# A two-layer hybrid trunk: tables, branch and first gather of the expert stage rearranged

### What does this kernel compute?

```python
def swiglu(x, w1, w3, w2):
    return (jax.nn.silu(x @ w1) * (x @ w3)) @ w2

def moe_swiglu(x, w_router, w1, w3, w2):          # w1, w3: 8 x 1024 x 3584, w2: 8 x 3584 x 1024
    logits = jnp.einsum('bsd,de->bse', x, w_router).astype(jnp.float32)
    top_v, top_i = lax.top_k(logits, TOP_K)       # TOP_K = 2
    top_p = jax.nn.softmax(top_v, axis=-1)
    gates = jnp.sum(jax.nn.one_hot(top_i, N_EXPERTS, dtype=jnp.float32) * top_p[..., None], axis=-2)
    out = jnp.zeros_like(x)
    for e in range(N_EXPERTS):
        out = out + gates[..., e:e + 1].astype(x.dtype) * swiglu(x, w1[e], w3[e], w2[e])
    return out

xn = rmsnorm(h, norm_ffn[1]); h = h + moe_swiglu(xn, ...); return rmsnorm(h, norm_final)
```

### What does the change do?

Six `extra_pass(q)` in chunks 7 to 12 of pass 0 become one `extra_passes()` in chunk 7, over all q at once. The count of extra passes is read before the loop of passes 3 to 7; the work behind the last pass stands as `final(total)` in both arms of the branch, the arm without extra passes first. There, the last scatter goes by token blocks, its squares are summed by halves, and the last split of unused rows is gone. The gather of pass 0 goes by halves into two banks, each scaled and split by itself. The weight pairs that pass 0 skipped are counted out, so a fifth unit is split ahead of the gather; the counts go to another bank.

```diff
-            def passes(eng, body, total_of):
+            def passes(eng, body, total_of, final):
 
                 def alike(a, b):
                     return a > 0 and [KINDS[max(a - 1, 0)], KINDS[a], (KINDS + "L")[a + 1]] == [
@@ -1878,23 +1883,24 @@
                     e = p + 1
                     while e < EXPERTS and alike(p, e):
                         e += 1
+                    if e == EXPERTS:
+                        eng.wait_ge(S["table_ready"], 2)
+                        total = total_of()
                     if e - p > 1:
                         with eng.Fori(p, e) as r:
                             body(r)
                     else:
                         body(p)
                     p = e
-                eng.wait_ge(S["table_ready"], 2)
-                total = total_of()
-                with eng.If(total > EXPERTS):
+                with eng.If(total < EXPERTS + 1):
+                    final(total)
+                with eng.Else():
                     with eng.Fori(EXPERTS, PASSES) as r:
                         with eng.If(r < total):
                             body(r)
                         with eng.Else():
                             eng.nop()
-                with eng.Else():
-                    eng.nop()
-                return total
+                    final(total)
 
...
-                total = passes(sp, body, lambda: load_total(sp))
-                past = sp.value_load(table_i[0:1, bass.ds(total, 1)], min_val=0, max_val=EXPERTS - 1)
-                for place in SKIPPED:
-                    wait_free(total, place)
-                    load(past, place)
-                sp.dma_start(gain_row, norm_final).then_inc(G["con_loaded"], 16)
-                for t in range(TT):
-                    sp.wait_ge(S["xs_ready"], TT + t + 1)
-                    sp.dma_start(out[t * P:(t + 1) * P, :], xs[:, t, :]).then_inc(G["out_stored"], 16)
-                sp.wait_ge(G["out_stored"], TT * 16)
+                def final(total):
+                    past = sp.value_load(table_i[0:1, bass.ds(total, 1)], min_val=0, max_val=EXPERTS - 1)
+                    for place in SKIPPED:
+                        wait_free(total, place)
+                        load(past, place)
+                    sp.dma_start(gain_row, norm_final).then_inc(G["con_loaded"], 16)
+                    for t in range(TT):
+                        sp.wait_ge(S["xs_ready"], TT + t + 1)
+                        sp.dma_start(out[t * P:(t + 1) * P, :], xs[:, t, :]).then_inc(G["out_stored"], 16)
+                    sp.wait_ge(G["out_stored"], TT * 16)
+
+                passes(sp, body, lambda: load_total(sp), final)
...
+                def gather_first():
+
+                    pe.wait_ge(S["sel_ready"], 1)
+                    for f in range(2):
+                        for k in range(4):
+                            for t in range(TT):
+                                last = pe.matmul(psum[6 + f][:, k * LIGHT:(k + 1) * LIGHT],
+                                                 h[:, t, (4 * f + k) * P:(4 * f + k + 1) * P], sel[:, t, 0:LIGHT],
+                                                 start=(t == 0), stop=(t == TT - 1))
+                        last.then_inc(S["gather_psum"], 1)
...
+                            if first(p) and c == 0 and i == 0 and j == 0 and k % 4 == 0:
+                                pe.wait_ge(S["xsel_lo_ready"], k // 4 + 1)
...
+                def final(total):
+                    turn(-1, total)
+                    for c in (-2, -1):
+                        down(c, total, end=True)
+                    pe.wait_ge(S["y_ready"], total * 2)
+                    pe.wait_ge(S["selT_ready"], total)
+                    for t in range(TT):
+                        for m in range(2):
+                            pe.matmul(last_bank(t, m), selgT[:, t * P:(t + 1) * P],
+                                      yexp[:, m * 512:(m + 1) * 512], start=True, stop=True
+                                      ).then_inc(S["scat_psum"], 1)
+
+                passes(pe, body, lambda: load_total(pe), final)
...
-                    split = [(p - 1, a) for a in places if not first(p) and not is_native(p - 1, at_place(a))]
-                    split += [(p, a) for a in places if not is_native(p, at_place(a)) and a < place]
-                    if len(split) >= PAIRS and not (first(p) and split[-PAIRS][1] in SKIPPED) and not (
-                            end and c == -1):
+                    split = [(p - 1, a) for a in places if not first(p) and not is_native(p - 1, at_place(a))
+                             and not (first(p - 1) and a in SKIPPED)]
+                    split += [(p, a) for a in places if not is_native(p, at_place(a)) and a < place
+                              and not (first(p) and a in SKIPPED)]
+                    if len(split) >= PAIRS and not (end and c == -1):
...
                 act.wait_ge(S["rt_arg"], 1)
                 act.activation(em, dm, ACT.Exp).then_inc(S["rt_exp"], 1)
+                hi(0, 2, 0)
...
+                def xsel_hi_first():
+                    for f in range(2):
+                        act.wait_ge(S["xsel_ready"], f + 1)
+                        act.activation(x_st[0][:, 4 * f:4 * f + 4, 0:LIGHT], xsel[:, 4 * f:4 * f + 4, 0:LIGHT],
+                                       ACT.Copy).then_inc(S["xsel_hi_ready"], 1)
...
-                total = passes(act, body, lambda: load_total(act))
-                taken(-1, total)
-                xsel_hi(total, False)
...
+                def final(total):
+                    taken(-1, total)
+                    for c in (-2, -1):
+                        finish(c, total, end=True)
+                    act.wait_ge(S["unit_done"], total * n)
+                    act.activation(yexp[:, 0:512], psum[4][:, :], ACT.Copy).then_inc(S["y_ready"], 1)
+                    for t in range(TT):
+                        for m in range(2):
+                            act.wait_ge(S["scat_taken"], total * 4 + (2 * t + m - 1))
+                            act.activation(xraw.rearrange("p k s -> p (k s)")[:, DM + m * 512:DM + (m + 1) * 512],
+                                           h[:, t, m * 512:(m + 1) * 512], ACT.Square, scale=DM ** -0.5,
+                                           accum_out=ss[:, 2 * t + m:2 * t + m + 1]).then_inc(S["sumsq_ready"], 1)
+                            act.wait_ge(S["sumsq_ready"], 4 * TT + 2 * t + m + 1)
+
+                passes(act, body, lambda: load_total(act), final)
...
-                    pool.wait_ge(S["sumsq_ready"], 4 * TT + t + 1)
-                    o.step(pool.tensor_scalar(rtmp[:, t:t + 1], ss[:, t:t + 1], 1.0, 1e-6, ALU.mult, ALU.add))
+                    pool.wait_ge(S["sumsq_ready"], 4 * TT + 2 * t + 1)
+                    o.step(pool.tensor_scalar(rtmp[:, t:t + 1], ss[:, 2 * t:2 * t + 1], 1.0, 1e-6, ALU.mult, ALU.add))
+                    pool.wait_ge(S["sumsq_ready"], 4 * TT + 2 * t + 2)
+                    o.step(pool.tensor_tensor(rtmp[:, t:t + 1], rtmp[:, t:t + 1], ss[:, 2 * t + 1:2 * t + 2], ALU.add))
                     o.run(pool.tensor_tensor(rstd[:, t:t + 1], rtmp[:, t:t + 1], con[:, C_HALF:C_HALF + 1],
...
+                def xsel_gain_first(f):
+                    dve.wait_ge(S["gather_psum"], f + 1)
+                    dve.tensor_tensor(xsel[:, 4 * f:4 * f + 4, 0:LIGHT],
+                                      psum[6 + f][:, 0:4 * LIGHT].rearrange("p (k s) -> p k s", s=LIGHT),
+                                      gain[:, 4 * f:4 * f + 4].unsqueeze(2).to_broadcast([P, 4, LIGHT]),
+                                      ALU.mult).then_inc(S["xsel_ready"], 1)
+
+                def xsel_lo_first(f):
+                    cut = (slice(None), slice(4 * f, 4 * f + 4))
+                    dve.wait_ge(S["xsel_ready"], f + 1)
+                    dve.wait_ge(S["xsel_hi_ready"], f + 1)
+                    dve.tensor_tensor(x_st[0][cut][:, :, LIGHT:2 * LIGHT], xsel[cut][:, :, 0:LIGHT],
+                                      x_st[0][cut][:, :, 0:LIGHT].bitcast(F32), ALU.subtract
+                                      ).then_inc(S["xsel_lo_ready"], 1)
...
-                select_x(0, is_heavy(0))
+                select_x(0, False)
                 lo(0, 1, 0)
-                xsel_gain(0, is_heavy(0))
-                xsel_lo(0, is_heavy(0))
+                xsel_gain_first(0)
+                xsel_lo_first(0)
+                xsel_gain_first(1)
+                xsel_lo_first(1)
...
-                def extra_pass(q):
-                    o.step(dve.scalar_tensor_tensor(sq3, pos, float(q), over, ALU.is_equal, ALU.mult))
-                    both = sq3.unsqueeze(1).to_broadcast([P, TT, NB3])
-                    o.run(dve.tensor_tensor(b8(t3), b8(sq3), eidx.unsqueeze(1).to_broadcast([P, BLOCKS, EXPERTS]),
-                                            ALU.mult))
-                    p3 = pick3.rearrange("p (t b) -> p t b", t=TT)
```

(147 more changed lines are left out.)

4 lines of the change are left out of this document (2 added, 2 removed).

### What does the profiler show before the change?

How to read it: one execution, slowest core, us unless ns; L and a number is a source line. 1 busy time by engine, 2 the same in 40 slices (tenths; PEclk the granted TensorE clock), 3 DMA queues, 4 the chain that set the end, 5 groups by cost and what they waited for, 6 DMA issues and landing times.

```text
span 1954.7 us, 34464 instructions
## 1 busy us (share of the span) xinstructions
PE 1830.0 (94%) x13336; PEld 1704.2 (87%) x13336; DVE 1533.6 (78%) x1912; ACT 1174.1 (60%) x1408; POOL 43.0 (2%) x35
## 2 busy tenths in 40 slices
PE   7889989989998889999998989999999999999997
PEld 7889979989998889988998879988888888988885
DVE  7875576855556886467768989899999999999996
ACT  4634456334443543445546766687888878887874
POOL 0010100000000010000000000000000000000000
PEclk9899999989999989999998999999999999999999
DMA  6336334555543335433575989899999999999994
GB/s 244 130 108 201 107 128 142 162 216 181 184 169 107 120 130 161 157 114 114 179 269 222 390 329 365 335 384 388 410 398 413 407 412 411 394 421 393 412 395 186
DMA packets 104902, 507.69 MB, mean 260 GB/s; under 512 B 16080, under 2 KB 32720, under 8 KB 57552
## 3 DMA queue, kind: packets, MB, share of 16 engines
q1 hardware_dynamic: 97392, 502.54, 67.1%
q10 hardware_dynamic: 7392, 3.54, 0.7%
HBM read 502.63 MB, written 3.41 MB: 259 GB/s over the span
## 4 chain that ended last, share of the span: by engine, by line
PE 32%; DVE 14%; issue 5%; ACT 1%; DVEq 0%; POOL 0%; POOLq 0%; ACTq 0%
PE banks_all L2067 15%; DVE wm_lo L2373 9%; PE banks_all L2112 5%; PE banks_all L2082 3%; PE banks_all L2097 2%; PE banks_all L2030 2%; PE banks_all L805 1%; PE banks_all L549 1%; PE banks_all L2042 1%; PE banks_all L784 1%; DVE w_lo L1148 1%; DVE acts L2385 1%; DVE work_c L1453 0%; DVE hm L2402 0%; DVE work_c L1455 0%
## 5 line engine op out<-in xcount | busy, mean ns | idle before, releaser
L2373 DVE TENSOR_TENSOR wm_lo<-ring,wm_hi 128x2048 fp32r<-128x2048 f32 x322 | 729.7, 2285 | 4.0 <-ACT wm_hi L2174 3.7
L2174 ACT ACTIVATE wm_hi<-ring 128x2048 fp32r<-128x2048 f32 x322 | 604.8, 1910 | 10.8 <-DMA ring<-moe_units 8.1
L1148 DVE TENSOR_TENSOR w_lo<-raw,w_hi 128x1024 fp32r<-128x1024 f32 x208 | 257.3, 1249 | 123.1 <-ACT w_hi L838 121.5
L2067 PE MATMUL banks_all<-wm_hi,xm 128*128 128x256 f32 x2016 | 291.9, 291 | 21.7 <-DVE xm L2357 21.7
L2067 PEld LDWEIGHTS banks_all<-wm_hi,xm 128*128 128x128 f32 x2016 | 268.1, 195 | 42.8 <-ACT wm_hi L2174 16.4
L838 ACT ACTIVATE w_hi<-raw 128x1024 fp32r<-128x1024 f32 x208 | 216.6, 1055 | 108.7 <-PE banks_all L784 35.0
L2067 PE MATMUL banks_all<-wm_lo,xm 128*128 128x256 f32 x1792 | 258.5, 288 | 11.1 <-DVE wm_lo L2373 10.8
L2067 PEld LDWEIGHTS banks_all<-wm_lo,xm 128*128 128x128 f32 x1792 | 234.8, 195 | 16.2 <-DVE wm_lo L2373 15.5
L549 PE MATMUL banks_all<-x_hi,w_hi 128*128 128x256 f32 x1088 | 164.1, 295 | 8.6 <-ACT w_hi L838 7.6
L549 PE MATMUL banks_all<-x_hi,w_lo 128*128 128x256 f32 x1088 | 154.1, 285 | 8.3 <-DVE w_lo L1148 8.3
L549 PE MATMUL banks_all<-x_lo,w_hi 128*128 128x256 f32 x1088 | 156.2, 287 | 1.2 <-DVE x_lo L423 1.2
(11 more groups left out here) (374 smaller groups left out, 2362.8 us busy)
## 6 DMA issues: line engine op xcount, KB each, us to landing
ring<-moe_units SPq DMA_DIRECT2D x336, 1024.0 KB, 8.1
raw<-mix_units SPq DMA_DIRECT2D x208, 512.0 KB, 3.9
work_c<-dense_units SPq DMA_DIRECT2D x16, 1024.0 KB, 4.8
raw<-dense_units SPq DMA_DIRECT2D x12, 1024.0 KB, 4.8
dcv<-dense_units SPq DMA_DIRECT2D x5, 1024.0 KB, 4.7
h<-x SPq DMA_DIRECT2D x2, 512.0 KB, 4.2
gates<-cdiag SPq DMA_DIRECT2D x2, 512.0 KB, 8.2
flat_u<-work_e ACTq DMA_DIRECT2D x2, 512.0 KB
```

Of the source, the lines that this page charges most:

```text
L1148: o.run(dve.tensor_tensor(w_lo[pair_of(u)][cut], raw[u % MIX_SLOTS][cut], w_hi[pair_of(u)][cut].bitcast(F32), ALU.subtract), S["unit_lo"])
L2067: last = pe.matmul(out, x_st[a][:, k, :], w[b][:, k, :], start=(j == 0 and k == 0), stop=(j == len(products) - 1 and k == KD - 1))
L2174: act.activation(pair_at(p, place)[0], slot_at(place), ACT.Copy).then_inc(S["unit_hi"], 1)
L2373: dve.tensor_tensor(b, slot_at(place), a.bitcast(F32), ALU.subtract).then_inc(S["unit_lo"], 1)
```

### How fast was the old version?

| | before |
|---|---|
| median of 3 runs | 1956.44 us |
| profiled execution, own time | 1956.59 us |
| its span | 1954.7 us |
| TensorE busy | 1830.0 us (94%) |
| VectorE busy | 1533.6 us (78%) |
| ScalarE busy | 1174.1 us (60%) |
| DMA mean | 260 GB/s |
| VectorE, low parts of expert units (L2373) | 322 x 2285 ns |

### Faster or slower?

New time over old: 0.9946, so faster.

| | before | after |
|---|---|---|
| median | 1956.44 us (5 runs, 1955.36 to 1957.24) | 1945.62 us (5 runs, 1944.28 to 1946.92) |
| ratio | | 0.9946, 95% interval 0.9931 to 0.9960 |
| span of the profiled execution | 1954.7 us | 1944.4 us |
| TensorE busy | 1830.0 us | 1825.0 us |
| VectorE busy, instructions | 1533.6 us, 1912 | 1527.1 us, 1864 |

The kernel is faster by 10.8 us; 8.2 us were forecast.

A forecast was written before the change was run, and what follows sets the result against it. VectorE was taken to bound pass 0 (busy 29.28 of 30 us), and TensorE the stretch that follows. The terms 4 + 1 + 3.2 + 1 - 1 = 8.2 us gave 1948.2 us, range 1944.0 to 1953.5.

The forecast's parts named there:

- Tables at once: Pass 0, VectorE: six extra-pass tables taking 9.6 us become about 3.2 us of operations; 4 us counted as gain.
- The limit that was to eat 2.4 us of it: Pass 0: of some 6.4 us saved, TensorE at about 7.8 us per chunk and nearly full DMA engines leave 4 us.
- Gather by halves: Pass 0: half of the scaling and of both splits, each about 0.7 us, hides under the gather's second half: 1 us.
- Early fifth split: Ahead of the gather of pass 0: ScalarE's work, which isn't the limit, so it gains 0.
- The end: Count and branch after the last loop: TensorE goes on at once and an unused split of rows disappears, 3.2 us.
- Squares by halves: Kernel's end: with the first token block early, it ends about 1 us sooner than the serial squares.
- SyncE's jump behind its last wait: Kernel's end: SyncE now jumps over the other branch after its last wait, costing 1 us.

### Why the prediction came out right, and which of its terms were off

The kernel got faster by 10.8 us (ratio 0.9946, 0.9931 to 0.9960), 10.3 us in the profile, and the main cause, with 4.8 of these, is VectorE's time in pass 0 of the experts. There the six computations of the tables for extra passes, 1.6 us each, stood in the chain of waits of a stretch in which VectorE was busy 29.28 of 30 us. With them back and all else changed, pass 1 began 113.31 us after the rows of pass 0 were ready, against 108.51 us with the tables at once and 113.30 us in the kernel before; the kernel took 1952.1 us, 5.5 us more than a kernel on the same chip with the tables at once and only the count of extra passes read late. The second cause, at the end, is a jump over the code of the extra passes that TensorE no longer makes: 2.7 us came there, and with the jump put back alone 2.35 of them went again.

- **Tables at once, forecast 4 us: 4.8 us.** The estimate for the eleven operations (3.2 us) met 3.1 us. The cost of a small operation is mostly fixed: 0.18 us for 16 columns, 0.31 us for 144. The Trainium skill, "VectorE: DVE Perf Modes", section "The TRN2 errata — SBUF-src ops pay a fixed extra latency per instruction", says that a single large operation pays that latency once and many small ones pay it each time; the trace agrees (ten small operations for a sixth of the tables took 1.6 us, eleven larger ones for all of them 3.1 us).
- **The limit that was to eat 2.4 us of it** (TensorE at 7.8 us for a chunk, and the DMA engines) was set too tight. Of the 6.6 us that VectorE lost in work (9.7 less 3.1), 4.8 came through and 1.8 did not: VectorE now waited 2.3 us for ScalarE's results, behind TensorE's products, where it had waited 0.3 us, and TensorE was the chain from 1107 to 1134 us. No row gives 7.8 us: TensorE was busy 98.86 us in the stretch of 108.51, 7.1 us for each of 14 chunks. With the tables left out altogether another 2.24 of 3.1 us came through; only in that kernel were TensorE (30.00 of 30 us) and the DMA engines (417 GB/s, share 1.01) both full. The argument "394 GB/s at a share of 0.98 cannot give much more" failed: the same stretch later moved 400 to 417 GB/s.
- **Gather by halves, forecast 1 us:** 0.75 us against the kernel before by the timeline, and 0.90 us when the gather alone was made whole again; in that run it reached pass 1 undiminished. The profile shows 1.87 us there because the gather itself took 6.20 us in place of 6.79 and began 0.53 us earlier, 1.1 us in all, and that is luck as far as the runs show. The length of the gather follows TensorE's granted clock, which is full at its start and falls to half within it: 6.71 to 6.79 us at a mean of 0.53, in two kernels with the gather whole and in one with it in halves, and 6.04 to 6.34 us at 0.57 to 0.60 in five with halves. The start lay between 1029.5 and 1031.1 us in all eight kernels; new ahead of it is only ScalarE's early fifth high part, and the kernel without that began latest, at 1031.1 us, but one with it began at 1030.95.
- **Early fifth split, forecast 0:** 0. With it undone the stretch to pass 1 took 108.49 us, against 108.51.
- **The end, forecast 3.2 us for TensorE's stop and the unused split:** 2.7 us. The cause is the jump over the large arm of the branch, the one with the extra passes: with that arm first and jumped over, as before, TensorE stood 2.86 us again although the count had been read early, and with the count read late but the usual arm first neither TensorE nor VectorE stopped. The size was off because a stop isn't all loss: without it TensorE reached the next product 3.36 us sooner, but then waited 0.93 and 0.94 us for VectorE's low parts, and the piece behind took 7.90 us in place of 7.22. The prediction named the count and the branch together; the reading of the count ahead gave nothing where the usual arm comes first. Behind the stop the granted clock was 0.79 before and 0.76 with the old order, with a piece at 1.2 GHz, and 1.00 without a stop; that cost no time here, as VectorE's low parts and not the products set the pace. The Trainium skill, "Runtime: NRT & Kernel Launch", section "Instruction fetch mechanics", says that a taken branch to instructions outside the small window already fetched must wait for their fetch; the trace agrees as far as it shows an engine idle for 2.86 us with nothing to wait for.
- **Squares by halves, forecast 1 us:** 1.29 us by the timeline, from the copy of the outputs to the last scaling (8.67 to 7.38 us). It wasn't tried alone, and the scatter by token blocks is in the same number.
- **SyncE's jump behind its last wait, forecast 1 us lost:** 0.77 us lost in the profile, and with the old order of the arms 0.81 us came back. The order was changed on all engines at once, so that it is SyncE's jump is argued.

Together the profile gives 0.53 + 1.34 + 4.79 + 0.44 + 2.68 + 1.29 - 0.77 = 10.3 us. The 2.1 us over the forecast are 0.8 from the tables, about 1.1 from an earlier and faster gather that the change doesn't explain, and 0.2 from terms that missed in either direction and nearly cancelled (the end -0.5, the gather by halves -0.25, the squares and SyncE +0.5, passes 1 to 7 +0.4). What remains open: why the stretch up to the gather was shorter, where in the gather the clock falls and whether the change moved that, and why the kernel with the six tables back took 5.5 us more than the one with the count read late on the same chip, where the stretches of pass 0 give 4.8; its passes 1 to 7 took 0.8 us longer (777.74 against 776.91 us), but the other kernels with all else changed, which have the same code there, also differ (775.39 to 776.91 us).

### What carries over to other kernels?

In a stretch where one engine is busy 98% of the time, take small bookkeeping off that engine first: count its operations, not their columns, and do all cases in one operation with a broadcast. Don't write off the rest as lost because the next engine looks nearly full: with the DMA engines at a share of 0.98, pass 0 still got 4% shorter, and 6% with the tables left out. Of a stop on one engine, subtract what that engine will then wait for others: 3.36 us sooner was worth 2.7. Where a rare case needs much code behind a branch, put the usual arm directly behind the test, and look at what the last engine to finish must then jump over.

### What did the runs show of the hardware?

- A jump over the large arm stopped TensorE for 2.86 us, VectorE in the same kernel not at all, and, as is argued from the end of the span, SyncE behind its last wait for about 0.8 us. In the kernel before, with the count read right ahead of the jump, VectorE stood 3.95 us, of which about 1.5 are a wait for ScalarE that the other kernels have too.
- Behind a stop of TensorE of 2.86 and 3.19 us the granted clock was 0.76 and 0.79 over the next 7 to 8 us, with a piece at 1.2 GHz in it, against 1.00 at 2.4 GHz without a stop.
- The same 32 small products of the gather took 6.04 us at a mean granted clock of 0.60 and 6.79 us at 0.53.
- The share of the DMA engines reads 0.98 at 394 to 403 GB/s and 1.01 at 417 GB/s, so at a share of 0.98 there is still some room.
